# Weights stored in the order in which each load takes them, one DMA per group

## The edit

The host cuts every weight into the pieces that the loads take and stores each piece as [128, 8 * columns]: one contiguous row per partition. A load is then one transfer with one row of 4 to 16 KB read per partition (2 to 8 KB written), where it was eight rows per partition of 512 to 2,048 bytes read. The four (or three) loads of a projection group become one: 4 or 3 column ranges of the matrix lie side by side in the piece. The order of loads, what they wait for, and the layout in SBUF stay.

```diff
-    ada_w_d = din("ada_w", [2, D, 3 * D])
+    ada_w_d = din("ada_w", [2, 6, 128, 4096])
-    w_in_e_d = din("w_in_even", [1, D, 4128])
+    w_h0_d = din("w_h0", [6, 128, 4096])
+    w_v0_d = din("w_v0", [4, 128, 2048])
+    w_low_d = din("w_low", [128, 1024])
-    w_in_o_d = din("w_in_odd", [1, D, 4096])
+    w_h1_d = din("w_h1", [8, 128, 3072])
+    w_v1_d = din("w_v1", [4, 128, 2048])
+    w_o_d = din("w_o", [2, 2, 128, 4096])
...
-        def w_view(w2d):
-            return w2d.rearrange("(kc p) n -> p kc n", p=128)
+        def flat(w):
+
+            return w.rearrange("p k n -> p (k n)")
...
-                    pe.wait_ge(*ld_h0[n % 2].at((n, len(cols0(n)) - 1)))
+                    pe.wait_ge(*ld_h0[n % 2].at(n))
...
             def load_m0(cg):
-                eng.dma_start(out=ada0[cg], in_=w_view(ada_w_d[0])[:, :, cg * 512:(cg + 1) * 512]).then_inc(*ld_m0[cg].up("a"))
+                eng.dma_start(out=flat(ada0[cg]), in_=ada_w_d[0, cg]).then_inc(*ld_m0[cg].up("a"))
...
             def load_h0(n):
                 if n >= 2:
                     pool.wait_ge(*p_u0.at(last0([u for u in units0(n - 2) if u[0] not in "lyz"])))
-                for j, (place, c0, ncol) in enumerate(cols0(n)):
-                    eng.dma_start(out=Wh[n % 2][:, :, place:place + ncol], in_=w_view(w_in_e_d[0])[:, :, c0:c0 + ncol]).then_inc(*ld_h0[n % 2].up((n, j)))
+                eng.dma_start(out=flat(Wh[n % 2]), in_=w_h0_d[n]).then_inc(*ld_h0[n % 2].up(n))
...
             def load_l1(h):
-                w = w_view(w_in_o_d[0])
                 if h >= 2:
                     pool.wait_ge(*p_u.at((h - 2, "g1")))
-                for j, (name, c0) in enumerate((("k", 1024), ("q", 0), ("g", 3072))):
-                    eng.dma_start(out=W1[h % 2][:, :, 128 * j:128 * (j + 1)], in_=w[:, :, c0 + 128 * h:c0 + 128 * (h + 1)]).then_inc(*ld_wh[h % 2].up((h, name)))
+                eng.dma_start(out=flat(W1[h % 2]), in_=w_h1_d[h]).then_inc(*ld_wh[h % 2].up(h))
...
+    rows = lambda w: np.ascontiguousarray(w.reshape(8, 128, -1).transpose(1, 0, 2)).reshape(128, -1)
+    cut = lambda w, n, size: np.stack([rows(w[:, i * size:(i + 1) * size]) for i in range(n)])
```

More of the change, by code:

```diff
@@ L373, in build_program @@
     gn_e_d = din("gn_even", [1, D])
-    w_out_e_d = din("w_out_even", [1, D, D])
-    w_in_o_d = din("w_in_odd", [1, D, 4096])
+    w_h1_d = din("w_h1", [8, 128, 3072])
+    w_v1_d = din("w_v1", [4, 128, 2048])
     ret_dec_d = din("ret_decay", [1, 2, 8])
     gn_o_d = din("gn_odd", [1, D])
-    w_out_o_d = din("w_out_odd", [1, D, D])
+    w_o_d = din("w_o", [2, 2, 128, 4096])
     fnw_d = din("final_norm_w", [D])
@@ L559, in build_program @@
         ld_gr = line("ld_grow", [0, 1], 16)
-        ld_h0 = [line("ld_W0_%d" % i, [(n, j) for n in range(i, 6, 2) for j in range(len(cols0(n)))], 16) for i in range(2)]
+        ld_h0 = [line("ld_W0_%d" % i, list(range(i, 6, 2)), 16) for i in range(2)]
         ld_v0 = [line("ld_Wv0_%d" % i, list(range(i, 4, 2)), 16) for i in range(2)]
@@ L570, in build_program @@
         ld_cs = line("ld_cossin", ["c", "s"], 16)
-        ld_wh = [line("ld_Wh%d" % i, [(h, w) for h in range(i, 8, 2) for w in "kqg"], 16) for i in range(2)]
+        ld_wh = [line("ld_Wh%d" % i, list(range(i, 8, 2)), 16) for i in range(2)]
         ld_wv = [line("ld_Wv%d" % i, list(range(i, 4, 2)), 16) for i in range(2)]
@@ L908, in unit @@
                 else:
-                    pe.wait_ge(*ld_wh[h % 2].at((h, "g")))
+                    pe.wait_ge(*ld_wh[h % 2].at(h))
                     hT_ready(1, int(u[1]))
@@ L1738, in load_m0 @@
             def load_m0(cg):
-                eng.dma_start(out=ada0[cg], in_=w_view(ada_w_d[0])[:, :, cg * 512:(cg + 1) * 512]).then_inc(*ld_m0[cg].up("a"))
+                eng.dma_start(out=flat(ada0[cg]), in_=ada_w_d[0, cg]).then_inc(*ld_m0[cg].up("a"))
             def load_m1(la, cg):
                 W = Wm1 if (la, cg) in ((1, 4), (1, 5)) else Wm
-                eng.dma_start(out=W, in_=w_view(ada_w_d[la])[:, :, cg * 512:(cg + 1) * 512]).then_inc(*ld_m1.up((la, cg)))
+                eng.dma_start(out=flat(W), in_=ada_w_d[la, cg]).then_inc(*ld_m1.up((la, cg)))
             def load_h0(n):
@@ L1753, in load_v0 @@
                     pool.wait_ge(*p_u0.at(last0([("v", g - 2, i) for i in range(6)])))
-                c0 = 512 + 256 * g if g < 2 else 3072 + 256 * (g - 2)
-                eng.dma_start(out=Wv[g % 2], in_=w_view(w_in_e_d[0])[:, :, c0:c0 + 256]).then_inc(*ld_v0[g % 2].up(g))
+                eng.dma_start(out=flat(Wv[g % 2]), in_=w_v0_d[g]).then_inc(*ld_v0[g % 2].up(g))
             def load_o(la, hf):
-                w = [w_out_e_d, w_out_o_d][la]
-                eng.dma_start(out=Wo[hf], in_=w_view(w[0])[:, :, hf * 512:(hf + 1) * 512]).then_inc(*ld_o[hf].up(la))
+                eng.dma_start(out=flat(Wo[hf]), in_=w_o_d[la, hf]).then_inc(*ld_o[hf].up(la))
             def setup():
@@ L1849, in load_v1 @@
                     pool.wait_ge(*p_u.at((2 * g - 4, "v5")))
-                eng.dma_start(out=Wv1[g % 2], in_=w_view(w_in_o_d[0])[:, :, 2048 + 256 * g:2048 + 256 * (g + 1)]).then_inc(*ld_wv[g % 2].up(g))
+                eng.dma_start(out=flat(Wv1[g % 2]), in_=w_v1_d[g]).then_inc(*ld_wv[g % 2].up(g))
             def decayed(h):
@@ L1896, in gpsimd_program @@
             load_v0(1)
-            eng.dma_start(out=Wl, in_=w_view(w_in_e_d[0])[:, :, 4000:4128]).then_inc(*ld_l.up("l"))
+            eng.dma_start(out=flat(Wl), in_=w_low_d).then_inc(*ld_l.up("l"))
             handlers = {"E": ends0, "A": gains0, "B": flagged0, "K": states0, "R": scaled0}
@@ L2119 @@
     c1[:, C1_POS:C1_POS + 4] = np.concatenate([255 - s_, 127 - s_, s_, 128 + s_], axis=1)
-    shared = dict(consts=consts, consts1=c1, norm_w=f32(norm_w), ada_w=f32(ada_w), ada_b=f32(ada_b), w_in_even=f32(w_in_even),
+    rows = lambda w: np.ascontiguousarray(w.reshape(8, 128, -1).transpose(1, 0, 2)).reshape(128, -1)
+    cut = lambda w, n, size: np.stack([rows(w[:, i * size:(i + 1) * size]) for i in range(n)])
+    ada, w0, w1 = f32(ada_w), f32(w_in_even)[0], f32(w_in_odd)[0]
+    w_h0 = np.stack([rows(np.concatenate([w0[:, c0:c0 + ncol] for _, c0, ncol in cols0(n)], axis=1)) for n in range(6)])
+    w_h1 = np.stack([rows(np.concatenate([w1[:, c0 + 128 * h:c0 + 128 * (h + 1)] for c0 in (1024, 0, 3072)], axis=1)) for h in range(8)])
+    shared = dict(consts=consts, consts1=c1, norm_w=f32(norm_w), ada_w=np.stack([cut(ada[la], 6, 512) for la in range(2)]), ada_b=f32(ada_b), w_h0=w_h0, w_v0=cut(np.concatenate([w0[:, 512:1024], w0[:, 3072:3584]], axis=1), 4, 256), w_low=rows(w0[:, 4000:4128]),
                   hgrn_lb=f32(hgrn_lb), gla_gk_w=f32(gla_gk_w), gla_gk_b=f32(gla_gk_b), gn_even=f32(gn_even),
-                  w_out_even=f32(w_out_even), w_in_odd=f32(w_in_odd), ret_decay=f32(ret_decay), gn_odd=f32(gn_odd),
-                  w_out_odd=f32(w_out_odd), final_norm_w=f32(final_norm_w))
+                  w_o=np.stack([cut(f32(w)[0], 2, 512) for w in (w_out_even, w_out_odd)]), w_h1=w_h1, w_v1=cut(w1[:, 2048:3072], 4, 256), ret_decay=f32(ret_decay), gn_odd=f32(gn_odd),
+                  final_norm_w=f32(final_norm_w))
     in_maps = []
```

## What the kernel has to compute

```python
for l in range(2):
    shift, scale, gate = split(silu(cond) @ ada_w[l] + ada_b[l], 3)      # ada_w[l]: 1024 x 3072
    h = rms_norm(x, norm_w[l]) * (1 + scale) + shift
    p = h @ w_in[l]                                                      # 1024 x 4128, 1024 x 4096
    # layer 0: HGRN2 and GLA heads, layer 1: retention; scans in both directions over q, k, v and gates of p
    o = group_rms_norm(bidir_scan(...), gn_w[l]) * silu(gates of p)
    x = x + gate * (o @ w_out[l])                                        # 1024 x 1024
y = rms_norm(x, final_norm_w)
```

## The kernel as it stood

| what | value |
|---|---|
| median of 3 runs | 884.08 us (883.35 to 945.0) |
| profiled execution, its own time | 885.95 us |
| its span (slowest core, core 2) | 884.4 us |
| spans of the 8 cores | 877.0 to 884.4 us |
| mean granted TensorE clock | 0.870 to 0.877 of full speed |
| busy: PE / DVE / ACT / POOL | 79% / 55% / 58% / 27% of the span |
| chain that ended last | PE 56%, issue 13%, ACT 11%, DVE 10%, DMA 8%, POOL 1% |
| of which DMA of ada_w / of x | 6% / 2% |
| DMA packets, bytes | 110,586, 81.65 MB |
| of these the software queue (GpSimd's) | 74,048, 33.87 MB written |

### Profiler output for the unedited kernel

One profiled execution on the slowest core, in us unless ns is written; L12 is line 12 of the kernel. 1 busy time (PEld: TensorE's weight loads), 2 busy tenths in 40 slices (PEclk: granted clock), 3 DMA queues, 4 the chain that ended last, 5 costly groups with the idle time before them and its releaser, 6 DMA issues.

```text
span 884.4 us, 14557 instructions; the slowest of 8 cores (877.0 to 884.4 us)
## 1 busy us (share of the span) xinstructions
PE 702.7 (79%) x4468; PEld 399.7 (45%) x4536; DVE 487.5 (55%) x811; ACT 516.5 (58%) x883; POOL 237.4 (27%) x297
## 2 busy tenths in 40 slices
PE   1047897795968889999967686999999999985994
PEld 0043464354634547564422243565655566443341
DVE  2243656495567855735620477435655575553397
ACT  3647856696898656645454244346666676665243
POOL 7001133151343322330235000032344134321100
PEclk9998886796988879699755979899999999986698
DMA  9999155164254230353085965751564457131075
GB/s 180 265 137 112 24 54 87 16 78 60 40 63 73 22 58 16 62 79 45 14 208 47 193 192 167 142 60 43 78 90 54 85 79 97 30 107 36 25 261 213
DMA packets 110586, 81.65 MB, mean 92 GB/s; under 512 B 50312, under 2 KB 102180, under 8 KB 110512
## 3 DMA queue, kind: packets, MB, share of 16 engines
q0 software_dynamic: 74048, 33.87, 34.2%
q1 hardware_dynamic: 36464, 46.86, 16.6%
HBM read 90.99 MB, written 23.59 MB: 130 GB/s over the span
## 4 chain that ended last, share of the span: by engine, by line
PE 56%; issue 13%; ACT 11%; DVE 10%; DMA 8%; POOL 1%; DVEq 1%; another core or an unknown queue 0%; ACTq 0%; POOLq 0%; SPq 0%
PE P L711 22%; DMA mem<-ada_w 6%; PE P L906 5%; PE P L729 4%; PE O L875 4%; PE P L875 3%; PE S L788 2%; DMA mem<-x 2%; PE S L787 2%; PE O L833 2%; DVE mem L1537 2%; PE O L835 2%; PE O L996 1%; DVE mem L1572 1%; ACT mem L1279 1%
## 5 line engine op out<-in xcount | busy, mean ns | idle before, releaser
L711 PE MATMUL P<-hT,mem 128*128 128x512 bf16 x1140 | 291.3, 406 | 30.3 <-DVE mem L1474 15.2
L711 PEld LDWEIGHTS P<-hT,mem 128*128 128x128 bf16 x1176 | 117.4, 103 | 171.5 <-issue 66.6
L1089 ACT ACTIVATE mem<-mem 128x1024 bf16<-128x1024 f32 x36 | 38.0, 1056 | 81.1 <-DVE mem L1580 74.6
L1871 POOL TENSOR_TENSOR mem<-mem 128x512 bf16<-128x512 f32 x24 | 27.7, 1154 | 139.4 <-ACT mem L1281 139.4
L1780 POOL TENSOR_TENSOR xe<-mem,zero 128x8 f32<-128x8 f32 x36 | 11.5, 321 | 146.8 <-DVE mem L1483 146.5
L1483 DVE TENSOR_TENSOR_SCAN mem<-consts_sb,mem 128x516 f32<-128x516 f32 x36 | 48.6, 1349 | 3.7
L729 PE MATMUL P<-mem,hT 128*128 128x256 bf16 x384 | 46.8, 281 | 2.0 <-ACT mem L1117 0.9
L875 PE MATMUL O<-mem,ogT 128*128 128x512 bf16 x189 | 48.1, 409 | 0.2
L787 PE MATMUL S<-mem 128*128 128x64 bf16 (+1 forms) x192 | 40.4, 210 | 8.7 <-DVE mem L1546 5.9
L875 PE MATMUL P<-mem,ogT 128*128 128x512 bf16 x186 | 46.3, 401 | 0.8 <-DVE mem L1572 0.2
L906 PE MATMUL P<-mem,hT 128*128 128x256 bf16 x384 | 45.4, 273 | 0.2 <-DVE mem L1619 0.2
(11 more groups left out here) (201 smaller groups left out, 1415.2 us busy)
## 6 DMA issues: line engine op xcount, KB each, us to landing
mem<-ada_w POOLq DMA_DIRECT2D x12, 1024.0 KB, 11.6
mem<-x SPq DMA_DIRECT2D x24, 512.0 KB, 15.2
y<-mem SPq DMA_DIRECT2D x24, 512.0 KB, 3.2
mem<-w_in_odd POOLq DMA_DIRECT2D x24, 256.0 KB, 6.4
mem<-y SPq DMA_DIRECT2D x12, 512.0 KB, 4.1
mem<-w_in_even POOLq DMA_DIRECT2D x21, 256.0 KB, 9.6
st_r<-mem SPq DMA_DIRECT2D x16, 256.0 KB, 2.8
mem<-w_in_even POOLq DMA_DIRECT2D x6, 512.0 KB, 10.7
```

Source lines behind the costliest of these rows:

```text
L711: mm = eng.matmul(bank[:, :], lhsT=W[:, kc, c0:c0 + 128], rhs=hT[:, kc, tok0:tok0 + 512], start=kc == 0, stop=kc == 7)
L1089: eng.activation(out=junk, in_=src, func=AF.Square, accum_out=stat[:, b:b + 1]).then_inc(*line_.up(key + ("sq",)))
```

## Measured

Slower: a run takes 1.7% more time than it did.

The changed kernel takes 898.93 us (median of 4 runs, 896.28 to 899.4) against 883.72 us: a ratio of 1.0174, 95% interval 1.0144 to 1.0204. It is slower by about 15 us, outside the range that was predicted (860 to 893). The interval reaches across 1.02, so whether it is slower by more or by less than 2% stays open. The ratio leaves out the one run of the kernel before, 945.0 us, that fell in a slower state of the chip.

A forecast was written before the change was run, and what follows sets the result against it. The prediction took DMA to bound the kernel at the start of the program. Its sum was 884 - 6 (fewer packets) - 1 (fewer issues) = 877 us, with a range of 860 to 893.

The forecast's parts named there:

- That the start is bound by DMA: Start of the program: DMA bounds it; projections need four modulation weights and every block of x, starting at 68.17 us.
- 19 ns per packet, so 6 us off the first 54 us: Weight queue at the start: 19 ns per packet beside the bytes, over 5,440 packets and 16 engines, saves 6 us.
- Taking turns by packets: Rival: queues sharing engines alternate by packets, 8 KB weight rows push back x; 904 us; slower by over 2% chance 0.14.
- its first part: At the start: x lands at about 70 us, not before 54, and projections start some 10 us later than 68.17.
- Its second part: At the reload of x between the layers: a second loss like that at the start, making 904 us.
- The saved issues, 1 us: GpSimd: some 35 transfers fewer at about 0.9 us each, but 1% of the chain of waits, so 1 us saved.

## Looking back

### Why the prediction was wrong

The prediction took 6 us off the start for packets saved and 1 us for issues saved, 877 us in all. The kernel took 898.93 us. The main cause of the slower time is the share of the DMA engines at the start. Where both queues have work (GpSimd's with the weights, SyncE's with small loads and then x), each takes as many packets as the other, and a row is a packet: 1,406 weight packets to 1,369 of the other queue from 20 to 44 us before the change, 658 to 665 after it. A row of the modulation weights grew from 2 KB read to 16 KB, a row of x stayed at 4 KB, and the share of x's queue in the bytes read fell from 64% to 18%. The total of this stretch did not grow (326 to 314 GB/s). x was in far too late: ScalarE began its last norm of a block of x at 75.47 us instead of 45.77, and the first projection started at 87.2 us instead of 68.6 (medians of the cores), 18.6 us lost. About 5 us were gained back between the layers. With the same merged transfers but each row short again (2 KB read) the kernel took 884.03 us, ratio 1.000: its first projection began at 73.9 us, so 13 of the 18.6 us were gone, and the 5 us that stayed were made up between the layers.

Point by point:

- **That the start is bound by DMA, and that the first projection needs the modulation weights and all of x:** right, and it is what made the loss. The four modulation weights did come 21 us earlier (33.5 us instead of 54.4), and it helped nothing, as x came after them.
- **The term "19 ns per packet, so 6 us off the first 54 us", with the landing of x left where it was:** this is the step that failed. The start became 18.6 us longer, not 6 us shorter. The sum had no term for a later x. The 19 ns themselves were had from a line through two stretches of the queue in company of different loads (the first shared with x, the second nearly alone, with packet times that add up to 109% of the engines, so they overlap), and they are no time that the engines as a whole can give back: the two queues read 326 GB/s with the short rows and 314 with the long ones from 20 to 44 us. Over the first 54 us they read 16.5 MB instead of 15.7 (medians of the cores), worth some 3 us of the 6 (an estimate), but x's queue moved 2.7 MB in them instead of 6.8.
- **Taking turns by packets as the strongest way to the other side, at 904 us:** the mechanism was named and is the one that happened at the start, but all outcomes slower by over 2% together were given a chance of 14%. That its 904 us come near the measured 898.93 is in part luck: it had a start 10 us later and a second loss of 10 us, and the runs show 18.6 us later and then 5 us gained. The trace of the kernel before bore the mechanism out: the two queues' packets, counted in the stretch where both work, were already as good as equal. The size of its first part was put at 10 us and was 18.6 us. Two things were left out. The weights of the first projections, needed last, also take turns against x; with them held back until x was in the first projection started at 69.4 us and the kernel took 880.72 us. And the small loads ahead of x, with 128 packets each, were held up as well: from 10 to 32 us x's queue moved 0.17 MB in 504 packets (core 5), where it had moved 3.53 MB, and ScalarE could take the decay logits only at 32.8 us, where it had been 15.5 us.
- **Its second part, another such loss where x is loaded again between the layers:** the opposite came. The weights of layer 1 are issued some 13 us ahead of that x. In many transfers with rows of 512 bytes read they moved slowly (0.64 MB against 0.97 MB in the first ten-microsecond window) and were still there when x came; merged and with long rows they are through sooner. The wait for x in the chain, 10.9 to 18.8 us on the eight cores before, went to 11 us on three of them and out of the chain on five. With the loads at the start as before and only the later ones changed the kernel took 880.95 us, ratio 0.9956 (0.9935 to 0.9976). Rows of 1 to 1.5 KB in merged transfers gained the same 5 us; whether the row or the merging does it no run shows. The sum had no term for this wait.
- **The saved issues, 1 us:** GpSimd has 32 instructions fewer (some 35 were forecast), its busy time fell from 237 to 194 us, and it is 1% of the chain in both. No run isolates it; layer 1 after its first value projection takes 322.2 us in both kernels, so little can have come from it.

What stays open: why, with short rows stored in slabs, the two queues read 5% less in the same stretch, which goes with its start at 73.9 us. Open too is whether the start can be made shorter at all: with the first projection weights held back and the small loads let through before the modulation weights, the first projection still began at 71.1 us and the kernel took 880.57 us.

### What to carry to other kernels

When two queues work at once, count their packets in the stretch where both are busy; if the counts agree, bytes are shared in the ratio of the row lengths, and lengthening the rows of one queue slows the other. Lengthen rows of 512 bytes where a queue works alone, or rows whose data is what is waited for, and hold loads that are not needed yet until the needed ones are in. Look for small loads ahead of the data in the other queue: each of their packets costs a turn. In a stretch that is bound by total bytes fewer packets bring little.

### What the runs showed of the hardware

- The one-to-one turns held in all eight kernels, with weight rows of 2, 8 and 16 KB read and x rows of 4 and 16 KB: 1,406 to 1,369, 1,369 to 1,373, 1,315 to 1,315, 847 to 852, 658 to 665, 516 to 524 and 439 to 440 packets from 20 to 44 us, and 225 to 225 from 20 to 32 us in the one whose weight queue is empty soon after. A row of 16 KB is one packet: half the row length added 4,992 packets, as many as there were rows.
- A small load suffers most. The decay logits, 128 packets, took 7.9 us from issue to landing before, 26.8 us beside weight rows of 16 KB, and 2.9 us when the modulation weights were issued only after it.
- From 20 to 44 us two queues together read 310 to 334 GB/s per core whatever the rows, down to 2 KB. With one queue and rows of 512 bytes read it was slower, about 0.64 MB written in some seven microseconds where rows of 8 to 12 KB read gave 0.97 and rows of 1 to 1.5 KB 1.10; the last two also have their transfers merged.
